# A hybrid Hyena/GQA/MLA/MoE step: the layer-0 gate chunks of the modulation taken first in their stage, the folding of moved rows ahead of attention

**Profile.** One profiled execution on the slowest core, in us unless ns is written; L12 is line 12 of the kernel. 1 busy time (PEld: TensorE's weight loads), 2 busy tenths in 40 slices (PEclk: granted clock), 3 DMA queues, 4 the chain that ended last, 5 costly groups with the idle time before them and its releaser, 6 DMA issues.

```text
span 971.7 us, 11466 instructions
## 1 busy us (share of the span) xinstructions
PE 809.6 (83%) x4037; PEld 447.3 (46%) x4037; DVE 378.7 (39%) x844; ACT 271.2 (28%) x631; POOL 88.3 (9%) x134
## 2 busy tenths in 40 slices
PE   2797999999888997999870779888899989997760
PEld 0234775545433455555430445455554555554320
DVE  1568083355154341422113434665652333221114
ACT  0234012120441241222112335465541332221111
POOL 2000000000000012000004002202200030000002
PEclk9998999999988995999996779899899979999995
DMA  8991236259990077999997927102106489999975
GB/s 236 360 339 35 87 101 197 87 180 348 252 356 0 1 277 292 370 413 411 411 394 245 392 92 261 55 34 88 45 11 251 142 336 386 412 410 412 392 253 194
DMA packets 87247, 232.21 MB, mean 239 GB/s; under 512 B 9280, under 2 KB 19297, under 8 KB 86873
## 3 DMA queue, kind: packets, MB, share of 16 engines
q1 hardware_dynamic: 72418, 193.88, 54.6%
q0 software_dynamic: 8192, 27.15, 8.4%
q10 hardware_dynamic: 6584, 10.49, 3.1%
HBM read 216.60 MB, written 17.78 MB: 241 GB/s over the span
## 4 chain that ended last, share of the span: by engine, by line
PE 59%; DMA 16%; DVE 9%; issue 7%; ACT 4%; DVEq 2%; ACTq 2%; SPq 1%; POOLq 1%; POOL 0%
PE ps L861 52%; DMA ring<-in_moe_w_up_dram 5%; PE ps L868 4%; DMA arena<-in_moe_w_up_dram 3%; DVEq L1853 2%; DMA ring<-in_moe_w_down_dram 2%; PE ps L1091 2%; ACTq L641 1%; DMA ring<-in_w_mod_dram 1%; DMA h_rows<-xn 1%; DMA arena<-y_rows,rows_out 1%; SPq L658 1%; ACT hT L1570 1%; DMA hT<-h_rows,rows_in 1%; DVE negmax L1906 1%
## 5 line engine op out<-in xcount | busy, mean ns | idle before, releaser
L861 PE MATMUL ps<-arena 128*64 128x256 f32 (+13 forms) x1108 | 246.6, 462 | 27.4 <-DMA arena<-in_moe_w_down_dram 8.8
L861 PEld LDWEIGHTS ps<-arena 128*64 128x64 f32 (+4 forms) x1108 | 129.9, 175 | 125.2 <-issue 68.9
L861 PE MATMUL ps<-ring,hT 128*128 128x512 f32 (+2 forms) x384 | 136.5, 516 | 9.8 <-issue 6.3
L861 PE MATMUL ps<-ring,arena 128*64 128x256 f32 (+1 forms) x864 | 124.8, 432 | 15.2 <-DMA ring<-in_moe_w_up_dram 7.5
L861 PEld LDWEIGHTS ps<-ring,hT 128*128 128x128 f32 x384 | 74.6, 196 | 68.6 <-issue 63.8
L861 PEld LDWEIGHTS ps<-ring,arena 128*64 128x64 f32 x864 | 60.7, 136 | 64.8 <-issue 38.9
L868 PE MATMUL ps<-ident,arena 128*128 128x128 f32 (+2 forms) x332 | 52.8, 303 | 20.0 <-DVE hT L1912 5.6
L1527 ACT ACTIVATE arena<-ps 128x256 f32<-128x256 f32 (+5 forms) x88 | 38.8, 454 | 94.5 <-PE ps L861 88.0
L2237 DVE TENSOR_TENSOR arena<-arena,ps 128x128 f32<-128x128 f32 x37 | 10.6, 287 | 134.4 <-ACT arena L1632 134.4
L861 PE MATMUL ps<-hT,ring 128*128 128x384 f32 x192 | 62.1, 486 | 0.0
L861 PE MATMUL ps<-ring,condT 128*32 128x512 f32 x384 | 51.9, 667 | 10.8 <-DMA ring<-in_w_mod_dram 7.6
(11 more groups left out here) (287 smaller groups left out, 813.1 us busy)
## 6 DMA issues: line engine op xcount, KB each, us to landing
ring<-in_w_mod_dram SPq DMA_DIRECT2D x48, 1024.0 KB, 9.6
ring<-in_moe_w_down_dram SPq DMA_DIRECT2D x24, 1024.0 KB, 17.6
ring<-in_moe_w_gate_dram SPq DMA_DIRECT2D x42, 512.0 KB, 14.1
ring<-in_moe_w_up_dram SPq DMA_DIRECT2D x42, 512.0 KB, 16.5
arena<-in_moe_w_gate_dram SPq DMA_DIRECT2D x32, 512.0 KB, 8.8
arena<-in_moe_w_up_dram SPq DMA_DIRECT2D x32, 512.0 KB, 10.2
arena<-in_moe_w_down_dram SPq DMA_DIRECT2D x13, 1024.0 KB, 12.3
ring<-in_ev_w_in_dram SPq DMA_DIRECT2D x9, 1024.0 KB, 12.9
```

What stands on the lines that cost most here:

```text
L861: mm = pe.matmul(out, lhsT, rhs, **kw)
```

**Old kernel.**

| what | value |
|---|---|
| time, median of 3 | 973.58 us (968.92 to 974.46) |
| profiled execution, its own time | 973.58 us |
| its span | 971.7 us |
| PE busy | 809.6 us (83%) |
| DVE busy | 378.7 us (39%) |
| ACT busy | 271.2 us (28%) |
| chain that ended last: PE, DMA, DVE, ACT | 59%, 16%, 9%, 4% |
| mean granted TensorE clock | 0.921 of full speed |

**Task.**

```python
def modulation(cond, l):
    return jax.nn.silu(cond) @ w_mod[l] + b_mod[l]
...
def layer(x, l, mod, mixer):
    sh1, sc1, g1, sh2, sc2, g2 = jnp.split(mod, N_MOD, axis=-1)
    y, aux = mixer(_rmsnorm(x, norm_mix[l]) * (1.0 + sc1) + sh1)
    x = x + g1 * y
    h = _rmsnorm(x, norm_ffn[l]) * (1.0 + sc2) + sh2
    x = x + g2 * _moe(h, router_w, router_bias, moe_w_gate[l], moe_w_up[l], moe_w_down[l])
    return x, aux
```

**Modification.** The order of the chunks in "gqa" becomes: both halves of (0, G1) first, then (0, SH2), (0, SC2), (1, SH1), (1, SC1). The ring's order of weights follows it. All three mod_steps 8, 9 and 10 stand ahead of the query transposes on PE and ScalarE. The moved rows lie in the arena instead of in the rotary table, GpSimd no longer waits for all of qk_ready ahead of the moves, and VectorE's folding stands ahead of the attention loop instead of behind it. The arena columns of the moved rows are among those that attention overwrites with turned probabilities (arena[:, 4608:7680]). The wait for a store ahead of a gate's copy goes; that of a shift or scale chunk stays.

```diff
-    "gqa": halves((0, SH2), (0, SC2), (1, SH1), (1, SC1), (0, G1)),
+    "gqa": halves((0, G1), (0, SH2), (0, SC2), (1, SH1), (1, SC1)),
...
-        moved_rows = {"start": flat_hT[:, 512:], "gqa": ropeq[:, :, :, :].rearrange("p a b c -> p (a b c)"), "mla": arena[:, 20020:]}
-        row_total = qkgain[:, 0, 0:16]
+        moved_rows = {"start": hT[:, :, :].rearrange("p a b -> p (a b)")[:, 512:], "gqa": arena[:, 6656:], "mla": arena[:, 20020:]}
...
-            first = [c for c in CHUNKS[where] if c in MOVED].index((l, v, half)) // 2
-            return moved_rows[where][64 * half:64 * half + 64, 64 * first:64 * first + 64]
+            first = CHUNKS[where].index((l, v, half)) - sum(u in (G1, G2) for _, u, _ in CHUNKS[where])
+            return moved_rows[where][64 * half:64 * half + 64, 16 + 64 * (first // 2):80 + 64 * (first // 2)]
...
-            pool.wait_ge(qk_ready, NT)
             for i in range(len(CHUNKS["gqa"])):
                 move_row("gqa", i)
...
-            mod_step("gqa", 8)
+            for i in (8, 9, 10):
+                mod_step("gqa", i)
             pe.wait_ge(qk_ready, NT)
...
-            mod_step("gqa", 9)
             loaded(pe, in_attn)
...
-            mod_step("gqa", 10)
             for t in range(NT):
                 drained_wait(pe, "qT", t)
...
-                    if i >= 2 and CHUNKS[where][i - 2] in MOVED:
-                        sent = MOVED.index(CHUNKS[where][i - 2])
-                        act.wait_ge(mod_out[sent % 2], 16 * (sent // 2 + 1))
                     if v in (G1, G2):
                         copy_out(name, 0, row, bank_of(name)[:, :])
                         return
...
-            for i in range(9):
+            for i in range(11):
                 mod_step("gqa", i)
             for t in range(NT):
                 copy_out("qT", t, qT[:, t, :, :].rearrange("p a b -> p (a b)"), bank_of("qT", t)[:, :])
-            mod_step("gqa", 9)
...
-            mod_step("gqa", 10)
...
-                total = (moved_rows[where][:, 128:144] if where == "start" else row_total)[rows].rearrange("p (j c) -> p j c", c=2)
+                total = moved_rows[where][rows, 0:16].rearrange("p (j c) -> p j c", c=2)
...
+            for i in range(11):
+                mod_step("gqa", i)
             for i in range(NPAIRS + 2):
...
             tile_join(NT - 1)
-            for i in range(11):
-                mod_step("gqa", i)
             moe(0)
```

**Effect.** The edit cost 1.4% of the run time.

| kernel | median | ratio to the kernel before | 95% interval |
|---|---|---|---|
| before (four runs, one more than above) | 971.57 us | 1 | |
| after | 985.62 us (983.57 to 986.64) | 1.0141 | 1.0102 to 1.0181 |

A forecast was written before the change was run, and what follows sets the result against it. Layer 0 attention was taken to wait for the last row's store, move and folding; the chain to about 278.3 puts the first exponential 14 us after 264.14, nothing returns later, giving 988 us, range 979 to 994.

The forecast's parts named there:

- About 6 us of bias products and selections move ahead of the inverse transform: Before layer 0 attention: gates-first takes nothing off TensorE; the tail after the last inverse transform starts 6 us later, about 6 us shorter.
- ScalarE stalls for a store as before: After the inverse transform: a row copy waits for a store of 7.58 us; that row now needs a store and 6.0 us move.
- that the last rows wait for stores alone: Ahead of attention: copy at 252.8, store landed about 261.0, second store to 270.5, issue and move to 277.
- Folding and first maxima end at about 278.3: On DVE ahead of attention: folding waits for the last row's move, so the first exponential comes 14 us after 264.14.
- Nothing comes back later: After attention: the folding gone from 305.8 gives nothing back, as PE runs 27.73 us of output projection without idling.
- the sum: Ahead of attention: copy 252.8, store 261.0, copies 263, second store 270.5, move 277, folding and first maxima 278.3.
- The strongest other way: Ahead of attention: stores and moves land in 2 to 3 us each, folding ends with key copies, about 972 us.

**Why the prediction was right, and where its chain was incomplete.**

The prediction was 988 us beside 973.58 before, 14 us slower; measured were 985.62 beside 971.57, 14 us slower, a ratio of 1.0141 (1.0102 to 1.0181).

**Main cause.** Attention now waits on VectorE until the last shift and scale rows have been stored, moved back and folded, and the new order, with the gates first, sends those rows last. The first exponential ran at 277.21 us in place of 264.14. With the folding put back behind attention (and the moved rows in the rotary table, as that needs) the kernel took 1.0044 (1.001 to 1.0078) of the time before; with that and without ScalarE's wait for the stores, 1.0004 (0.9969 to 1.004). Most of the loss is the way of the last row itself, one store, one move and the folding: with the folding behind attention and without ScalarE's wait it was 11.49 us from the first row copied behind the inverse transform to the first exponential; with the folding ahead of attention, but no copy and move of the last two halves waiting for those two places before, 20.05 us, and the kernel still took 1.0104 (1.0069 to 1.0138); in the changed kernel, where they do wait, 24.74 us.

- *About 6 us of bias products and selections move ahead of the inverse transform, and the tail behind it gets as much shorter.* It held: the first row behind the transform was copied at 252.47 in place of 246.83, 5.6 us later (predicted 252.8). That this is a shift and no cost is shown by the new order with the folding behind attention and without ScalarE's wait, whose 1.0004 can't be told from the time before.
- *ScalarE stalls for a store as before, and the row held up now needs a store and a move of its own.* It held: the copy came at 260.23 (the store was predicted to have landed at about 261.0), the second store took 8.24 us (7.58 taken) and the last move landed 5.8 us after its issue (6.0 taken).
- *The step that was incomplete: that the last rows wait for stores alone.* GpSimd also starts each move only when the move two places before has landed. In after the two waits ended together: the second store landed at 269.10 (260.86 + 8.24), and the move two places before had landed when VectorE folded it at 268.98. That the sum came out without this wait was luck: the chains happened to be equally long. When the last two halves were copied to rows of their own, so that ScalarE didn't wait for the stores, it was 24.81 us from the first row copy to the first exponential (24.74 in after); when only GpSimd's wait between the last moves was taken away, 24.23 us; with both waits gone, 20.05 us.
- *Folding and first maxima end at about 278.3.* The first exponential ran at 277.21, 1.1 us earlier. The chain went through the last half but one, whose store left at 260.86, and not, as the sum had it, through the last, whose store was to leave at 263; the longer second store took back a part of that. From the landing of the last move (275.88) to the exponential it was 1.3 us, as allowed.
- *Nothing comes back later, since PE runs the output projection without idling.* It held but for 1.3 us: the projection started 13.24 us later and took 27.73 us, as before, and from its start to the end of the span it was 666.1 us in place of 667.5.

The strongest other way, stores and moves landing in 2 to 3 us each so that folding ends with the key copies, did not come about: the two stores in the chain took 7.11 and 8.24 us. GpSimd's moves, of 16 KB each, took in the trace of after, from issue to landing (min/median/max), in the stretch from 200 to 300 us (eight moves)

```profile
DMA to landing us min/median/max: 4.4/5.9/8.4
```

and at 590 to 720 us (four moves)

```profile
DMA to landing us min/median/max: 2.3/3.0/4.9
```

while the windows view of the same trace (stretch, its length, busy time of PE, PEld, DVE, ACT and POOL, then granted clock, DMA share, GB/s) has

```profile
210.00:270.00 60.00, 49.71 (x270) 25.04 (x262) 18.54 (x40) 12.84 (x21) 4.71 (x7) 0.96 0.89 274
600.00:720.00 120.00, 105.22 (x558) 67.45 (x556) 68.55 (x126) 67.52 (x164) 26.12 (x40) 0.93 0.26 91
```

So the same small transfer took about twice as long (5.9 for 3.0 us) in a stretch where the DMA engines were busy at a share of 0.89 as where the share was 0.26. Within the later stretch the slowest move (4.9 us, issued at 610.46) ran beside a share of 1.04 from 610.5 to 614. No run changed the traffic alone, so it is not shown to be the reason. The Trainium skill, in "DMA: Bandwidth & Descriptors", section "Anatomy of one DMA — SWDGE (gpsimd) path", gives for DMAs of GpSimd a fit of 2.0 us plus the bytes over 436 GB/s, by which 16 KB would take an estimated 2.04 us; the fastest move of the later stretch (2.3 us) comes near it, those of the busier stretch (median 5.9 us) do not, and there the measurement decides.

**What to carry to other kernels.**

When a computation is moved ahead of a loop so that its buffers can be reused, read from the trace when its last input lands, not how long it runs: here foldings of 0.25 us held attention for 9 us (277.21 for the 268.32 us that the first exponential came at with the folding behind attention), and cost about 1 us at the same place when the rows had been sent early, ahead of the gates. Order the producers so that those with the longest way back (store, move, fold) go first, and those that need none of it last. And where rows alternate, count every wait of that kind along the way, the reader's as well as the writer's: with two chains of equal length, taking away one shows no gain (0.5 us at most here, 4.7 us with both).

**What the runs showed of the hardware.**

PE's granted clock fell around the start of attention in both kernels, not only where PE waited for the folding. The windows view of before (columns as above) has

```profile
256.00:264.00 8.00, 5.49 (x32) 3.99 (x31) 0.88 (x4) 7.18 (x13) 0.69 (x2) 1.00 1.08 205
264.00:272.00 8.00, 7.21 (x25) 3.28 (x25) 3.53 (x13) 4.83 (x23) 0.00 (x0) 0.57 1.05 384
272.00:280.00 8.00, 7.31 (x39) 3.33 (x37) 5.04 (x10) 4.00 (x12) 0.00 (x0) 1.00 1.04 407
```

and that of after

```profile
269.00:277.00 8.00, 0.00 (x0) 0.00 (x0) 2.05 (x11) 0.00 (x0) 1.35 (x2) 0.50 1.05 359
277.00:285.00 8.00, 7.18 (x24) 3.25 (x24) 4.30 (x17) 4.69 (x22) 0.00 (x0) 0.50 1.04 403
285.00:293.00 8.00, 7.39 (x39) 3.46 (x37) 5.04 (x10) 3.93 (x12) 0.00 (x0) 0.99 1.03 411
```

In after PE had no work from 269 to 277, and the clock stood at 0.50, the lower of its two levels (1.2 of 2.4 GHz). In before PE was busy for 5.49 of the 8 us ahead of attention, at 1.00, and its clock fell right behind. The first 8 us of attention ran at 0.57 in before and at 0.50 in after, the next 8 us at 1.00 and 0.99. From the first exponential to the output projection it took 40.28 us in after (317.49 - 277.21) and 40.11 us in before (304.25 - 264.14): the longer idle time of PE left attention no slower clock to speak of than it had before. What the lower level costs attention is not shown, as both ran most of its first 8 us there.
